# Mixture-of-experts block: two neighbouring rows of expert_w2 in each partition, and a transpose by every other column

### What does this kernel compute?

```python
def _moe(h, router_w, router_b, w1, b1, w2, b2):
    ...
    for e in range(N_EXPERTS):
        gu = tok @ w1[e] + b1[e]
        gate = jnp.minimum(gu[:, :D_EXPERT], SWIGLU_LIMIT)
        lin = jnp.clip(gu[:, D_EXPERT:], -SWIGLU_LIMIT, SWIGLU_LIMIT)
        act = (lin + 1) * gate * jax.nn.sigmoid(SWIGLU_ALPHA * gate)
        out = out + combine[:, e:e + 1] * (act @ w2[e] + b2[e])
```

### What does the change do?

A w2 chunk still holds the same 256 rows, but partition p now takes rows 2p and 2p + 1, which lie side by side in memory: one run of 8 KB where there were two of 4 KB. Product k of the chunk then pairs partition p with row 2p + k, so the columns of the activation have to be transposed in the same order: transpose j takes the even (j even) or odd (j odd) columns of a stretch of 256. `down` is unchanged.

```diff
         def w2_dram(e, c):
 
             return expert_w2[0][bass.ds(e, 1), c * 2 * P:(c + 1) * 2 * P, :].rearrange(
-                "a (k p) n -> p (a k) n", p=P)
+                "a (p k) n -> p (a k n)", p=P)
...
         def transpose_act(pe):
             for j in range(4):
-                mm = pe.transpose(ps_gate[:, j * P:(j + 1) * P], act_e[:, j * P:(j + 1) * P], ident[:, :])
+                rows = act_e[:, j // 2 * 2 * P:(j // 2 + 1) * 2 * P].rearrange("p (n k) -> p k n", k=2)[:, j % 2, :]
+                mm = pe.transpose(ps_gate[:, j * P:(j + 1) * P], rows, ident[:, :])
             return mm
...
             def load_w2(e, c):
-                sp.dma_start(w2_slot(c).rearrange("p (k n) -> p k n", k=2), w2_dram(e, c)).then_inc(w2_in[c], 16)
+                sp.dma_start(w2_slot(c), w2_dram(e, c)).then_inc(w2_in[c], 16)
...
                         for c in range(W2_CHUNKS):
-                            sp.dma_start(w2_slot(c).rearrange("p (k n) -> p k n", k=2), w2_dram(e, c)).then_inc(f_w, 16)
+                            sp.dma_start(w2_slot(c), w2_dram(e, c)).then_inc(f_w, 16)
```

### What did one profiled run look like?

The page is one execution under the profiler, slowest core; times in us unless marked ns, Lnnn a source line. Parts: engine busy times, 40 slices in busy tenths (PEclk is TensorE's granted clock), DMA queues, the critical chain, the costliest instruction groups (busy, mean ns, idle before and its releaser), DMA issues.

```text
span 1165.1 us, 12456 instructions
## 1 busy us (share of the span) xinstructions
PE 1116.8 (96%) x4780; PEld 436.4 (37%) x4780; DVE 220.5 (19%) x530; ACT 157.7 (14%) x299; POOL 15.1 (1%) x35
## 2 busy tenths in 40 slices
PE   7999999999999999999999999999989899999998
PEld 5464544533333333333333333333323232333332
DVE  1630011311111111111212111111111111111112
ACT  2114111311010101010111111011010101010000
POOL 0004000000000000000000000000000000000000
PEclk9999999899999999999999999999999999999999
DMA  9823637599999998999999999999999999999996
GB/s 342 306 106 145 242 118 293 222 369 417 417 418 418 418 418 328 417 417 418 419 417 417 418 417 418 418 418 418 418 418 418 418 418 419 418 418 417 418 418 258
DMA packets 86041, 432.32 MB, mean 371 GB/s; under 512 B 7760, under 2 KB 9320, under 8 KB 53256
## 3 DMA queue, kind: packets, MB, share of 16 engines
q1 hardware_dynamic: 84016, 431.27, 91.4%
q10 hardware_dynamic: 2008, 0.82, 0.3%
HBM read 431.01 MB, written 1.05 MB: 371 GB/s over the span
## 4 chain that ended last, share of the span: by engine, by line
PE 63%; DMA 18%; SPq 12%; DVE 4%; issue 2%; ACT 1%; DVEq 0%; ACTq 0%
PE bank L299 22%; DMA ring<-in_expert_w_dram 17%; PE bank L313 14%; SPq L381 7%; PE bank L939 7%; PE bank L321 5%; SPq L384 4%; PE bank L292 3%; PE bank L264 2%; PE bank L1091 2%; PE bank L1071 2%; PE bank L280 1%; PE bank L996 1%; PE bank L929 1%; ACT work L653 1%
## 5 line engine op out<-in xcount | busy, mean ns | idle before, releaser
L299 PE MATMUL bank<-ring,work 128*64 128x512 f32 x2048 | 455.5, 597 | 17.6 <-DMA ring<-in_expert_w_dram 16.8
L299 PEld LDWEIGHTS bank<-ring,work 128*64 128x64 f32 x2048 | 148.5, 137 | 318.4 <-issue 261.9
L313 PE MATMUL bank<-ring,work 128*64 128x512 f32 x1024 | 226.8, 595 | 5.5 <-ACT work L655 2.9
L313 PEld LDWEIGHTS bank<-ring,work 128*64 128x64 f32 x1024 | 73.8, 137 | 137.9 <-issue 137.9
L848 DVE TENSOR_SCALAR work<-bank 128x512 f32<-128x512 f32 x32 | 22.1, 692 | 499.6 <-PE bank L299 482.4
L939 PE MATMUL bank<-ring 128*128 128x512 f32 x224 | 98.5, 594 | 0.0
L647 ACT ACTIVATE work<-work 128x512 f32<-128x512 f32 x32 | 20.1, 629 | 490.3 <-DVE work L848 490.3
L321 PE MATMUL bank<-work,putT 128*128 128x512 f32 (+1 forms) x136 | 62.9, 605 | 0.9 <-DVE work L863 0.9
L292 PE MATMUL bank<-b_rows,bias_pick 128*64 128x512 f32 x256 | 60.6, 592 | 0.0
L264 PE MATMUL bank<-xn,pick 128*64 128x512 f32 x248 | 60.1, 605 | 0.0
L939 PEld LDWEIGHTS bank<-ring 128*128 128x128 f32 x224 | 41.9, 190 | 48.4 <-issue 48.1
(11 more groups left out here) (175 smaller groups left out, 500.1 us busy)
## 6 DMA issues: line engine op xcount, KB each, us to landing
ring<-in_expert_w_dram SPq DMA_DIRECT2D x384, 1024.0 KB, 20.1
ring<-in_w_in_dram SPq DMA_DIRECT2D x8, 2048.0 KB, 19.6
ring<-in_w_out_dram SPq DMA_DIRECT2D x2, 2048.0 KB, 8.0
ring<-in_w_branch_attn_dram SPq DMA_DIRECT2D x1, 2048.0 KB, 9.1
ring<-in_w_branch_pool_dram SPq DMA_DIRECT2D x1, 2048.0 KB, 7.9
ring<-in_w_in_dram SPq DMA_DIRECT2D x1, 1296.0 KB, 7.5
xs<-in_x_dram SPq DMA_DIRECT2D x2, 512.0 KB, 3.9
out_dram<-xs SPq DMA_DIRECT2D x4, 256.0 KB, 2.4
```

The costliest lines, as they stand in the source:

```text
L299: mm = pe.matmul(dst, hTe[:, at:at + SLOTS], w[:, q * BANK:(q + 1) * BANK], start=(k == 0 and not bias_first), stop=(k == KD - 1 and bias_ ...
L313: mm = pe.matmul(ps_out[SLOTS * half:SLOTS * (half + 1), :], actT_e[:, at:at + SLOTS], w[:, col:col + BANK], start=(k == 0), stop=(k == 2 ...
```

### What were the times without the change?

| | before |
|---|---|
| median of 3 runs | 1167.75 us (1164.7 to 1170.32) |
| span of the profiled execution | 1165.1 us |
| PE (TensorE matmul) busy | 1116.8 us, 96% |
| DVE (VectorE) busy | 220.5 us, 19% |
| ACT (ScalarE) busy | 157.7 us, 14% |
| moved by DMA | 432.32 MB, mean 371 GB/s |
| expert weights | 384 transfers of 1024 KB, median 20.1 us from issue to landing |

### What was predicted before the run?

The prediction took expert-weight transfers to pace the loop (queue 101.8% full from 700 to 1120 us), with PE nearly full too. Its sum was 1167.75 - 7.5 = about 1160 us; predicted 1160.3 us, 1154 to 1168 in 8 of 10 cases.

### What happened to the run time?

Run time stayed within half a per cent, down by 0.48%.

The kernel after takes 1161.55 us (median of 11 runs, 1158.35 to 1164.1), the kernel before 1166.84 us in the runs beside it. The ratio is 0.9952, 95% interval 0.9939 to 0.9965: faster by 0.48%, some 5.5 us, about three quarters of the 7.5 us forecast. The span of the profiled execution is 1160.0 us.

The account below looks back on a forecast made before the run.

Parts of the forecast that it names:

- the 7.5 us forecast: Expert loop after the DMA dry spell: faster w2 loads, 23 experts x 0.33 us = 7.6 us, taken as 7.5.
- its sum: Whole kernel: 1167.75 us less 7.5 us saved on w2 loads, about 1160 us; strided transposes expected to be free.
- The price: w2 loads in the expert loop: a chunk takes 2.48 us in place of 2.56, saving 0.33 us an expert.
- the 0.5% bound: Whole kernel's time: line between "faster" (chance 0.63) and "within 0.5%" (0.32); the forecast lay close to it.
- The way to the other side: Transposes on PE: strided read doubles them, 1.1 us an expert, some 20 us on top, about 1185 us; slower 0.05.

### Why was the prediction right, and where its sum was off?

**What made the kernel faster.** Near 445 us the transfers of the expert weights run dry for some microseconds, because SyncE waits for PE to free ring slots. After this dry spell they never stop, and PE waits for them; the kernel ends 13 to 14 us after the last of them lands. The forecast had this path right: w2 would load faster, only what is loaded after the dry spell would count, and PE had room for it. With w2 in 8 KB runs these transfers took 692 us from their restart to the last chunk, with 4 KB runs 699.5 us and with 2 KB runs 714 us. That is the cause of the gain: with the loads changed alone the kernel took 1159.97 us against 1166.62, ratio 0.9939 (0.9926 to 0.9952). The price came from one trace of the kernel before: w2 in 4 KB runs landed at 409 GB/s and w1 in 8 KB runs at 423. After the change both land at 422. Per expert the loop became 0.30 us shorter (two experts 60.25 us before, 59.65 us after), where 0.33 us was predicted; 0.30 x 23 = 7 us, which is what the loads alone gave.

**What a run costs.** A chunk of 1,048,576 bytes takes 2.48 us in 128 runs (423 GB/s) and 2.56 us in 256 (409). With 512 runs of 2 KB it landed at some 386 GB/s, 2.72 us. Spread over the core's 16 DMA engines, eight more runs on each cost 0.08 us and sixteen more 0.16 us: an estimate of about 10 ns a run on its engine both times. The whole kernel became 13.8 us slower with 2 KB runs, against 15 us worked out from that line. Why a run costs this wasn't measured, and no run here separates its length from the order in which memory is read.

**The dry spell swallowed the first part, as predicted.** The prediction counted only the experts loaded after the DMA had run dry. With 8 KB runs for the first eight experts alone the time did not move (ratio 1.0001, 0.9992 to 1.0009), the dry spell cost 8.3 us of transfers in place of 6.4, and the transfers restarted 206.3 us after PE began to transpose the activation of expert 0, as before. Had a saving counted wherever it was made, 2.4 us would have shown.

**The step that failed: the strided read is not free.** The prediction expected no cost from transposing every other column and said that no row showed such a read. The weight loads of the transposes took 209 ns in place of 140, their matmuls 283 ns in place of 273. With the transposes changed alone the kernel took 1167.8 us, ratio 1.0013 (1.0003 to 1.0024), 1.2 to 1.5 us slower. The traces show 0.7 us of it: 0.09 us an expert on PE (56.85 us for two in place of 56.67) for the seven experts ahead of the dry spell, which puts off the restart of the transfers. Behind the restart PE waits for the transfers anyway: from there to the last chunk it took 699.7 us, and 699.4 before. The Trainium skill, "SBUF — State Buffer", section "Door 1: The DMA port swizzle (why `[64,N]` ≈ `[32,N]`)", lets fp32 be strided by up to four elements for free; here a stride of two elements made a weight load half as long again, and the measurement decides.

**Where the 7.5 us became 5.5.** Some 0.6 us is the size of the saving: 23 x 0.30 = 6.9 us in place of 23 x 0.33 = 7.6, which the sum took as 7.5. Some 0.7 us is the strided read. The rest, about as much again, goes with the granted clock as far as the runs can tell. Executions with a mean clock of 0.994 or less took longer than those of 0.995 or more of the same kernel, by 2.4 us in the kernel after and 1.6 us in the kernel before (means). They were 6 of 11 executions of the kernel after and 4 of the 23 of the kernel before that it was last measured against. Among executions of 0.995 or more the whole change gained 6.5 us (mean 1159.99 against 1166.48, give or take 1.2), the loads alone 6.6 us (1159.87, 0.5), and the transposes alone cost 0.8 us (1167.24, 0.7). So the half microsecond by which the time of the transposes alone exceeds the 0.7 us of its trace probably goes with the clock too: 4 of its 12 executions had the lower one. This split was made after the times were known, on few executions, and whether the strided read brings the lower clock about more often is not shown. Nor do the times show a difference between the whole change and the loads alone: their intervals overlap, and the cost of the strided read rests on the kernel with the transposes alone and on the traces.

**How close to the bound it came.** A gain of 0.48% lies just short of the 0.5% bound, with an interval of 0.35% to 0.61% on both sides of it. The prediction had given more than 0.5% a chance of 0.63 and less 0.32. Its sum also started from 1167.75 us, a median of three runs; of eleven it is 1166.84.

**The way to the other side.** It supposed that the strided read doubled the transposes, 1.1 us an expert, with some 20 us on top and a time of about 1185 us. (20 us on top of the forecast of 1160 us would have been 1180; the sum doesn't close as it was written.) The direction was right and the size far off: the matmuls grew by 10 ns each and the weight loads by half, and of the 0.28 us an expert that the loads add only 0.09 us reached PE's pace.

### What carries over to other kernels?

When one queue loads tensors with runs of different lengths, slice its rate finely and set the stretches beside each other: the tensor with the longer runs shows what the other would get, and here it forecast the saving per expert to a tenth (0.33 us against 0.30). Then count only the bytes that move after the last time the queue ran dry, since a saving ahead of that point only makes the pause longer. Price what the new layout asks of the consumer as well, and look for how much of it is exposed where the consumer, and not the queue, sets the pace.

### What did the runs show of the hardware that was not expected?

- A weight load of 128 columns of f32 took 140 ns from neighbouring columns and 209 ns from every other column; with w2 loaded as before it was the same 209 ns.
- The mean granted clock differs between executions of the same kernel (0.992 to 0.997). In the profiled executions of the kernel after and of that with the loads alone it was 0.66 from 245 to 250 us, part of it at the lower level of 1.2 GHz in place of 2.4, though PE had been busy all of the 10 us ahead of that; the first down-projection took 8.39 and 8.44 us there, and 7.09 us in the other four. It puts off the restart of the transfers by 1.3 us. From 1155 us to the end the clock was at 0.73 and 0.50 in the same two, and their ends came 14.0 and 14.4 us after the last transfer, against 12.8 to 13.5 us in the others. Their mean clock was 0.993 and 0.992, and all six kernels but that with 2 KB runs had executions of 0.994 or less, so the layout of w2 isn't needed for it; what brings it about wasn't settled. Below are the windows of the kernel after from 240 us (stretch, length, busy time and instructions of PE, PEld, DVE, ACT and POOL, granted clock, DMA share, GB/s).

```profile
240.00:245.00 5.00, 5.00 (x16) 1.69 (x12) 2.31 (x5) 2.66 (x4) 0.00 (x0) 1.00 1.00 424
245.00:250.00 5.00, 5.00 (x19) 2.30 (x20) 1.53 (x5) 0.58 (x1) 0.00 (x0) 0.66 0.47 193
250.00:255.00 5.00, 5.00 (x26) 1.77 (x24) 0.00 (x0) 0.00 (x0) 0.00 (x0) 1.00 0.77 288
```
